# A decoder layer on eight cores: weight tiles queued behind the first blocks of x, and the first two modulated blocks made chunk by chunk together

## The edit

Blocks 0 and 1 of x come as two transfers each, of four chunks. GpSimd's queue issues the first pair of w_ada tiles, waits for both halves of block 0, issues the second pair, waits for the first half of block 1, and issues the rest. Both blocks are summed on TensorE behind pair 0. For each pair, the chunk is scaled and shifted for both blocks, and the gate products of both blocks wait for their chunks one by one. The filler matmuls (8 each time) stand ahead of pairs 6 and 7 and at the end. Three loads of constants for the mixer move from column tile 1 to 12, with waits where the mixer begins.

```diff
+    k.ld_xh = [sem(f"ld_xh{b}") for b in range(2)]
...
-        sp.dma_start(out=k.x[:, :, cols], in_=k.xT_d[:, :, cols]).then_inc(k.ld_x[b], 16)
+        if b < 2:
+            sp.dma_start(out=k.x[:, 0:4, cols], in_=k.xT_d[:, 0:4, cols]).then_inc(k.ld_x[b], 16)
+            sp.dma_start(out=k.x[:, 4:8, cols], in_=k.xT_d[:, 4:8, cols]).then_inc(k.ld_xh[b], 16)
+        else:
+            sp.dma_start(out=k.x[:, :, cols], in_=k.xT_d[:, :, cols]).then_inc(k.ld_x[b], 16)
...
-WARM = 6
-
-LAST = {5: (0, 1, 2), 6: (3, 4, 5), 7: (6, 7)}
-
+WARM = 8
 
 def head_chunks(c):
 
-    return [(0, c)] + [(1, d) for d in LAST.get(c, ())]
+    return (0, c), (1, c)
...
-        if c >= 5:
+        if c >= 6:
             tensor_warm(k)
...
-        if c == 1:
+        if c == 0:
             tensor_s1(k, 0, k.pb[4][:, 0:NS])
             tensor_prenorm(k, k.pb[0], None)
-        if c == 3:
             tensor_prenorm(k, k.pb[1], None)
...
     for b in range(2):
-        act.wait_ge(k.ld_x[b], 16)
         for c in range(8):
+            if c % 4 == 0:
+                act.wait_ge(k.ld_xh[b] if c else k.ld_x[b], 16)
             summed = scalar_square(k, k.x[:, c, b * 512:(b + 1) * 512])
...
         for c in range(8):
+            if c in (1, 2):
+                k.nc.gpsimd.wait_ge(k.ld_xh[0] if c == 1 else k.ld_x[1], 16)
             gpsimd_ada(k, 8 + c)
             gpsimd_ada(k, c)
...
-            if p == 0 and j == 1:
+            if p == 0 and j == 12:
                 k.nc.gpsimd.dma_start(out=k.kcm[:], in_=k.kc_d).then_inc(k.ld_kc, 16)
...
-                    if n == 0:
-                        pe.wait_ge(k.act_h, head_place(0, c))
+                    if n < 2:
+                        pe.wait_ge(k.act_h, head_place(n, c))
```

More of the change, by code:

```diff
@@ L428, in tensor_ada @@
     mm.then_inc(k.pe_ada, 1)
-WARM = 6
-LAST = {5: (0, 1, 2), 6: (3, 4, 5), 7: (6, 7)}
+WARM = 8
 def head_chunks(c):
-    return [(0, c)] + [(1, d) for d in LAST.get(c, ())]
+    return (0, c), (1, c)
 def head_place(b, c):
-    return [x for d in range(8) for x in head_chunks(d)].index((b, c)) + 1
+    return 2 * c + b + 1
 def tensor_head(k):
@@ L801, in tensor_h_ready @@
     if p != 2:
-        if p or bi:
+        if p:
             pe.wait_ge(k.act_h, (8, 24, 0, 56)[p] + 8 * bi)
@@ L1507, in tensor_prompt @@
 def tensor_prompt(k):
+    for loaded in (k.ld_kc, k.ld_wabd, k.ld_wxbd):
+        k.nc.tensor.wait_ge(loaded, 16)
     for i in range(-1, NU + 3):
@@ L2062, in vector_prompt @@
     dve, m = k.nc.vector, k.m
+    dve.wait_ge(k.ld_kc, 16)
     dve.wait_ge(k.pe_down, 32)
```

## The program it belongs to

```python
def layer(x, c, h0, conv0, S0, starts_sequence, lb, p):
    mod = (jax.nn.silu(c) @ w_ada + b_ada).reshape(c.shape[0], N_MOD, 1, D_MODEL)
    sh1, sc1, g1, shm, scm, gm, sh2, sc2, g2 = [mod[:, i] for i in range(N_MOD)]
    h = modulate(rms_norm(x, ln_ffn1_pre), sh1, sc1)
    x = x + 0.5 * g1 * rms_norm(swiglu(h, ffn1_w_gate, ffn1_w_up, ffn1_w_down), ln_ffn1_post)
    ...
```

## The kernel as it stood

| what | value |
|---|---|
| median of 3 runs (lowest, highest) | 1453.25 us (1452.54, 1510.64) |
| the profiled execution: its time, its span | 1452.96 us, 1451.9 us |
| granted TensorE clock, medians of the two dies | 0.980, 0.984 |
| TensorE matmul busy, of the span | 1309.7 us, 90% |
| TensorE busy in the 40 slices, first three tenths | 1, 5, 9 |
| GpSimd's queue, all of the run | 129.86 MB, 61.7% of 16 engines' span |
| SyncE's queue, all of the run | 25.99 MB, 6.1% of 16 engines' span |

### Its profile

One profiled execution on the slowest core, in us unless ns is written; L12 is line 12 of the kernel. 1 busy time (PEld: TensorE's weight loads), 2 busy tenths in 40 slices (PEclk: granted clock), 3 DMA queues, 4 the chain that ended last, 5 costly groups with the idle time before them and its releaser, 6 DMA issues.

```text
span 1451.9 us, 25015 instructions; the slowest of 8 cores (1445.4 to 1451.9 us)
## 1 busy us (share of the span) xinstructions
PE 1309.7 (90%) x8224; PEld 632.7 (44%) x8377; DVE 625.6 (43%) x1162; ACT 634.4 (44%) x1071; POOL 269.0 (19%) x511
## 2 busy tenths in 40 slices
PE   1599999999999997778898887899999999999994
PEld 0245444444444443334454443344444444444441
DVE  2312121035422016888888888476630035422006
ACT  3511112362121345778988888742232461111212
POOL 2122221112221122111222121111112111111120
PEclk9999999999999998999999998999999999999997
DMA  9898775459996469455677674646964756744374
GB/s 192 151 199 115 110 106 73 66 82 130 150 143 96 68 101 129 71 81 86 99 109 103 102 107 69 99 76 130 195 116 72 121 81 118 143 73 70 56 113 138
DMA packets 101308, 157.45 MB, mean 108 GB/s; under 512 B 10560, under 2 KB 33600, under 8 KB 101184
## 3 DMA queue, kind: packets, MB, share of 16 engines
q0 software_dynamic: 73008, 129.86, 61.7%
q1 hardware_dynamic: 28176, 25.99, 6.1%
HBM read 272.59 MB, written 13.05 MB: 197 GB/s over the span
## 4 chain that ended last, share of the span: by engine, by line
PE 74%; DVE 10%; issue 7%; ACT 4%; DMA 3%; DVEq 1%; ACTq 0%; SPq 0%
PE pb L741 21%; PE pb L730 20%; PE pb L774 20%; PE pb L1603 4%; DMA xT_sb<-xT 3%; PE pb L1672 2%; PE pb L564 2%; DVE tmp L621 2%; DVE regC L2225 1%; DVE regC L2269 1%; PE pb L427 1%; DVE sg L2156 1%; PE pb L826 1%; PE pb L837 1%; PE pb L824 1%
## 5 line engine op out<-in xcount | busy, mean ns | idle before, releaser
L741 PE MATMUL pb<-regA,ring 128*128 128x512 bf16 x1386 | 331.2, 380 | 1.2
L730 PE MATMUL pb<-regA,ring 128*128 128x512 bf16 x1352 | 324.9, 379 | 7.4 <-ACT regA L607 3.5
L774 PE MATMUL pb<-regC,ring 128*128 128x512 bf16 x1386 | 312.3, 379 | 3.0 <-DVE modpart L538 1.4
L1039 DVE TENSOR_TENSOR regC<-sg,pb 128x512 bf16<-128x512 f32 x176 | 121.0, 688 | 400.9 <-PE pb L741 369.0
L904 ACT ACTIVATE sg<-pb 128x512 f32<-128x512 f32 x176 | 105.0, 597 | 413.2 <-PE pb L730 407.1
L741 PEld LDWEIGHTS pb<-regA,ring 128*128 128x128 bf16 x1408 | 138.1, 98 | 167.0 <-issue 1.9
L774 PEld LDWEIGHTS pb<-regC,ring 128*128 128x128 bf16 x1408 | 137.0, 98 | 164.5 <-issue 1.2
L730 PEld LDWEIGHTS pb<-regA,ring 128*128 128x128 bf16 x1408 | 129.5, 97 | 147.4 <-issue 5.7
L1603 PE MATMUL pb<-regA,ring 128*128 128x512 bf16 x616 | 156.4, 396 | 11.4 <-ACT regC L1936 3.7
L922 ACT ACTIVATE regB<-pb 128x512 f32<-128x512 f32 x64 | 38.2, 596 | 201.2 <-PE pb L774 195.4
L399 POOL DMA_DIRECT2D ring<-w_down x120 | 63.5, 538 | 298.5 <-PE pb L774 185.8
(11 more groups left out here) (256 smaller groups left out, 1321.4 us busy)
## 6 DMA issues: line engine op xcount, KB each, us to landing
ring<-w_in POOLq DMA_DIRECT2D x96, 256.0 KB, 4.9
ring<-w_gate POOLq DMA_DIRECT2D x88, 256.0 KB, 5.6
ring<-w_up POOLq DMA_DIRECT2D x88, 256.0 KB, 5.5
ring<-w_down POOLq DMA_DIRECT2D x80, 256.0 KB, 5.1
ring<-w_ada POOLq DMA_DIRECT2D x72, 256.0 KB, 6.9
ring<-w_out POOLq DMA_DIRECT2D x40, 256.0 KB, 4.7
xT_sb<-xT SPq DMA_DIRECT2D x4, 2048.0 KB, 34.0
ring<-w_down POOLq DMA_DIRECT2D x40, 192.0 KB, 4.5
```

The lines of the kernel that those rows point to most:

```text
L730: mm = pe.matmul(pg[:], wg[:, c, :], k.hT[bi][:, c, :], start=(c == 0), stop=(c == 7))
L741: mm = pe.matmul(pu[:], wu[:, c, :], k.hT[bi][:, c, :], start=(c == 0), stop=(c == 7))
L774: mm = pe.matmul(py[:], wd[j // 8][:, j % 8, :], k.actT[bi][:, j, :], start=(j == 0), stop=(j == NJ - 1))
L1039: dve.tensor_tensor(k.actT[bi][:, j, :], k.sg[n % 2][:], k.pb[2 + n % 2][:], ALU.mult).then_inc(k.dve_act, 1)
```

## Measured

Run time went down by 0.58%.

The change made the kernel 0.6% faster: 1445.34 us, median of 20 runs, beside 1453.28 us for the kernel before in as many. The ratio is 0.9942, 95% interval 0.9927 to 0.9957; by the medians that is 7.9 us. In some runs of either kernel the cores of one die ran at a lower clock and the time was longer; the ratios leave such runs out. The profiled execution's slowest core is core 3, with a span of 1443.8 us (before: core 2, 1451.9 us).

What follows compares the result with a forecast made beforehand. The prediction took the load of x and its chunks to bound the first 65 us, then loading, with TensorE busy nearly without a gap behind them. 1453 - 14 won in the head + 3 of stalls = 1442 us, range 1436 to 1450.

Steps and rivals of the forecast that it cites:

- 14 us won in the head: First 65 us: the up product of block 0 starts at about 51 instead of 65 us, 14 us won.
- 3 us of stalls: Behind the head: loads of blocks 2 and 3 meet a ring with no tiles in store; 3 us given back.
- block 1 by 27 us and its root by 31: In the head: block 1 of x lands by about 27 us and its root is made by 31 us.
- loading as the limit: In the head, after block 1's root: loading x, w_ada and first gate and up tiles sets the pace, to nearer 50 us.
- 8.9 MB land at 212 GB/s: Head's loading: 8.9 MB, about 1.4 MB in the first 10 us, the rest at some 212 GB/s, ending at 46 us.
- 4 us for the queue's waits: Head's loading: the waits of the queue move its end from 46 us to nearer 50.
- the head's gain move the end by as much: Behind the head TensorE is busy 39.58 of 40 us, so the head's gain should move the end equally.
- The other side, 18 us of stalls behind the head: Behind the head: starved weights and a falling clock cost 18 us of stalls, giving 1457 us; no separate chance given.

## Review

### Why the prediction was right, and where its terms were off

The prediction was 1442 us (1436 to 1450); the kernel took 1445.34 us. It reckoned 14 us won in the head, the stretch up to the first products of the FFN, and 3 us given back to stalls behind it. The mechanism held, but that the sum came so near is in part luck: the head was put too high by about 3 us and the stalls by 1.8, and these two errors work against each other.

**The main cause** of the 7.9 us is the order of loading: GpSimd's queue of weight tiles lets the first two blocks of x through, so that their sums and modulated chunks are made while w_ada still lands. Without the queue's waits, and with all else of the change, the kernel took 1453.96 us, 1.0011 of the kernel before. Second to it, in the changed kernel, is the later load of the mixer's constants: put back at their old place they cost half of the gain (1449.18 us). In the old order of sums and chunks the move showed in the first down product, 3.4 us earlier, but not clearly in the time (1446.3 us without it, 1445.91 with it). With these two parts alone (and x in halves, which was not tried apart) the old order of sums and chunks gave 1445.91 us, a ratio of 0.9947 beside the change's 0.9942.

**Right: block 1 by 27 us and its root by 31, and then loading as the limit.** The forecast had block 1 of x in SBUF and its reciprocal root made by then, and the landing of weight tiles as what ends the head. On core 3 ScalarE squared block 1 from 25.06 us, its root was done at 31.57 us, and the head ended with the landing of the first up tile, at 53.28 us (so on seven of eight cores; on core 6 a chunk came last). With 8 of the 16 w_ada tiles, which leaves the shift's weights out, the first product for the sample tokens came 11.1 us earlier, at 45.4 us, and the time fell to 1432.78 us.

**Mis-sized: 14 us won in the head; it was 10 to 11.** The first up product, which the forecast went by, started at 54.7 instead of 65.1 us (mean of eight cores, 10.4 us won); the first product for the sample tokens, just behind it, at 56.5 instead of 67.5 us (11.0 us; 9.1 on core 3, the slowest). The forecast let 8.9 MB land at 212 GB/s, the rate of x and weights mixed as before, by 46 us, and allowed 4 us for the queue's waits. On core 3, 9.9 MB had landed when the up tile was there at 53.28 us: parts of the tiles behind it, 0.74 MB, were written meanwhile, and some small loads. And from 10 us on the rate was about 200 GB/s: 307 in the ten microseconds that were mostly x, but 160 and 161 from 30 to 50 us, with weights alone and the DMA engines as full as ever. The missing 1.0 MB is worth about 5 us at that rate, an estimate, and the lower rate about 2. The waits themselves left the engines no slack in these windows (busy 1.02 and 1.04 from 10 to 30 us), so the 4 us allowed for them hid over half of the miss, which is luck.

On core 3, alone of the eight, the clock adds to this: from 50 to 54 us TensorE was busy 1.68 us of the four, from 54 to 56 us its granted clock was 0.50, the lower of its two levels (1.2 of 2.4 GHz), and the first gate product took 3.22 us, where others take 1.89 us at a clock of 1.00.

**Mis-sized, and for a reason that the prediction passed over: 3 us of stalls; it was 1.2 us.** Blocks 2 and 3 of x are loaded right behind the head and compete there with the weight tiles, whose ring has little in store, as forecast; TensorE waited for up tiles. But the change also takes the mixer's constants out of this stretch, and the sum had no term for that. With the constants at their old place TensorE waited 4.4 us for up tiles behind the head (mean of eight cores), with the move 1.2 us, and the first down product came at 225.4 us instead of 221.5. The forecast of stalls held for a kernel that wasn't the one at hand.

The Trainium skill, in "DMA: Bandwidth & Descriptors", section "Issuing engines are not separate DMA queues", states that transfers started by different engines run on the same 16 DMA engines and interleave. The trace agrees: with the constants at their old place, on core 0 from 60 to 72 us, GpSimd's queue of tiles took 64.7% and SyncE's of x 39.6% of the 16 engines' time, 220 GB/s in all, and TensorE waited 5.22 us for one tile.

**Missed: what the mixer took.** The forecast let the head's gain move the end by as much, since TensorE has hardly a gap behind it. At the last down product of the first FFN the kernel was still 10.0 us ahead (551.0 instead of 561.0 us, mean of eight cores), at the second FFN 8.2. Of these 1.8 us, 1.4 went in the last 40 us of the mixer, behind its last state update. In that stretch TensorE was busy 31.7 us, beside 29.5 before, at a mean granted clock of 0.884, beside 0.925. The five other variants that were run lost from 0.4 us (clock 0.904 there) to 3.3 us (0.864), and over all six the loss grows as the clock falls. So the loss goes with the clock; what lowered the clock there was not tried and stays open. Of the change only the waits for the constants stand in the mixer, and the variant that lost 0.4 us is the one without them.

**The other side, 18 us of stalls behind the head,** was far off: the largest sum of waits for up tiles there on a core in any of the runs was 5.2 us.

### What to carry to other kernels

When a queue of weights and a load of activations start together, ask which of them the longest chain of work needs first, and hold the other back; the bytes stay as many, but work then goes on under them. Sum the loading phase by phase, since each kind of transfer had a rate of its own here, and count what is under way behind the tile that is awaited, since it lands in part with it. An earlier start meets a fuller DMA: look for transfers that nobody needs yet in the first stretch behind it.

### What was not expected of the hardware

The weights, converted from f32 to bf16 on the way, land at 160 GB/s as counted in bytes written, where the windows with mostly x show 307 to 325. Counted in bytes read the gap closes: the HBM read on the profile's page, 272.59 MB, is twice GpSimd's 129.86 MB and the 12.94 MB that SyncE's queue loads (25.99 less 13.05 written), together 272.66. A converted weight tile thus cost here about as much DMA time as an unconverted load of its f32 source would, an estimate from these rates.

0.33 MB of constants ahead of the weight tiles moved the first down product by 3.9 us. At 160 GB/s they would take 2.1 us; the rest fits a queue that has to share the engines with x in that stretch, but was not measured by itself.
